# Two passes over the slices of a projection job: the 256-column chunk first, then the 512-column chunks

## The chip, the cores and the metric

One core of one Trainium2 chip. The metric is the device time of one execution in microseconds (us), the median over the runs of a kernel. TensorE is written PE, its weight loads PEld, VectorE DVE, ScalarE ACT, GpSimd POOL and SyncE SP.

## What is computed

Two layers of a diffusion backbone over 1024 latent tokens and 256 context tokens, in float32. Each layer forms one modulated stream `u = h * (1 + scale) + shift`, multiplies it by one wide input matrix `w_in` (1024 rows, 62 tiles of 128 columns), and feeds three mixers from the result:

```
p = u @ w_in                                   # q, k, v, gates, branch inputs
k = rope(rms_norm(k)); q = rope(rms_norm(q))   # attention over [context ; latent] keys
br_a = (attention(q, k, v) * silu(z_a)) @ w_pa
br_b = (s_b * dwconv3(s_c * s_h) * silu(z_s)) @ w_ps
hc   = silu(layer_norm(dwconv31(c_a * sigmoid(c_g)) + b))
br_c = (hc * silu(z_c)) @ w_pc + b_pc
merged = sigmoid(g_a) * br_a + sigmoid(g_b) * br_b + sigmoid(g_c) * br_c
h = layer_norm(alpha * h + gate * (merged @ w_o))
```

In the first layer latent and context tokens both go through everything (1280 tokens). In the second, the last, only k and v need the context tokens; all else is on 1024.

## The kernel before

Channels lie on the partitions and tokens along the free dimension. Every projection is cut into **jobs**: one job makes one tile of 128 output channels for all its tokens. It runs over K slices of 128 input channels (K = 8 for the input and output projections, K = 4 for the branch projections, the M jobs) and accumulates in PSUM. Its tokens are cut into chunks of 512 columns, and what is left: `chunks(1280)` is 512, 512, 256; `chunks(1024)` is 512, 512; `chunks(768)` is 512, 256. Float32 accuracy comes from splitting both operands into a high and a low part of type fp32r, so that each slice and chunk takes three products: high weight by high stream, low weight by high stream, high weight by low stream. All three are matmuls with a weight load of their own, issued at L830 in `products`. A slice of a 1280-token job is thus nine products: six of 512 columns, three of 256.

Two jobs are in flight, on two PSUM slots of three banks each (`SLOT`, by the parity of the job). A job waits at its start until its slot was read (`sfree`), at slice 0 and in the middle (k = 4 of 8) until POOL has split that half of its weight tile (`wsplit`, POOL L692 and L694), and tells ACT and DVE at its last product that it is done (`mm`).

All engines follow an order written out by hand. PE's is in the function `_(pe)` from L820. In it, some jobs carry a **hook**, `before_k(k)`, called ahead of slice k, in which PE waits for another engine or does a small piece of other work, in the places where its input was expected to be ready:

- Jobs 2 to 5 of a layer: `to_tokens` and `to_keys` turn k, q and v results from channels to tokens (transposes at L904, in three pieces of 512, 512 and 256 tokens on two alternating PSUM banks; a piece waits until the one two before it has been copied out). In layer 0, job 2 turns K at k = 1, 2, 3 and Q0 at k = 5, 6, 7 (`tokens_kq0_inside`); job 3 turns the rotated keys `kd` at k = 5, 6, 7; job 4 turns Q1 at k = 2, 3, 5; job 5 turns Q2 at k = 1, 2, 3 and Q3 at k = 4, 5, 6 (`tokens_q23_inside`). ACT copies a finished job out of PSUM (`evac`, L1291) and the turned pieces (L1298), squares them (L1308); DVE and POOL make the root mean squares and the rotation; DVE ends with `kd` (L1770).
- The last z_c job and M job 2: the sums for a layer norm on PE (`mean_inside`, `var_inside`, matmuls by a matrix of ones at L910).
- M job 8 waits ahead of slice k for tile k of the attention branch (`s_ya`; DVE makes the last tile's low part, L2006, while it works off M job 7). M job 16 waits likewise for the conformer branch (`s_yc`, DVE L2010, after M job 15).
- Output projection, second token group (768 tokens in layer 0): job 0 has a sum at k = 3 and job 2 one at k = 4 (`sums_inside`).
- Layer 1, jobs 0 and 1: the first 512 tokens of both are done ahead (`job_begun`), the other tokens in `job_ended`, whose hook waits ahead of slice k for tile k of the new stream (`s_u`, DVE L2101).

Jobs with one kind of chunk alone (all of layer 1 but job 5 and the end of job 0; the first token group of the output projection, which is cut by 512), the first two jobs of layer 0 (`first_jobs`), the 24 gate tiles (`gate_matmul`, L1018, spread over the attention) and the attention itself are not touched.

Of the kernel before, what the change touches and what calls it, by code (L numbers as in the profile page):

```python
# [14 lines left out]
KD = D // P  # L15
# [41 lines left out]
GRP = 512  # L57
# [27 lines left out]
def chunks(n):  # L85
    return [(c, min(512, n - c)) for c in range(0, n, 512)]
# [11 lines left out]
def group(l, g):  # L98

    return (0, GRP) if g == 0 else (GRP, TL[l] - GRP)  # L100
# [35 lines left out]
def wide(i):  # L136

    return W3 if I_M <= i < I_OUT else D


def tile_of(n):

    l = 0 if n < NJ else 1
    return l, n - J0[l]


def is_kept(n):

    l, i = tile_of(n)
    return l == DEPTH - 1 and i >= I_OUT + KD  # L150
# [6 lines left out]
def jobs_of(n):  # L157

    l, i = tile_of(n)
    return l * ((NJ - N_G) // 2) + (i - (N_G if i >= I_ZA else 0)) // 2 + 1  # L160
# [160 lines left out]
def build(nc, hT_in, cvec, wmod0, wmod, w8, w4, vecs, gains, rope, ident_in, outT):  # L321
    with ExitStack() as ctx:
        def sem(name):
            return ctx.enter_context(nc.semaphore(name))
# [8 lines left out]
        def at(name, shape, dt, offset):  # L333
            return nc.alloc_sbuf_tensor_at(name, shape, dt, offset=offset)
# [10 lines left out]
        Uh = at("Uh", [P, KD, TALL], F32R, rU)  # L345
        Ul = at("Ul", [P, KD, TALL], F32R, rU + HALF)
# [55 lines left out]
        def split_of(n):  # L402

            l, i = tile_of(n)
            j = (i - I_OUT) % KD
            if l == DEPTH - 1 and i >= I_OUT and j < len(keep):
                return okh[j], okl[j]
            return wh[n % 2], wl[n % 2]
# [60 lines left out]
        wsplit = [sem(f"w_split{i}") for i in range(2)]  # L469
# [350 lines left out]
        def _(pe):  # L820
            mmul = nc.tensor.matmul

            def products(n, T, k, hi, lo, first, last, which=(0, 1, 2), c0=0, s0=0):

                at = SLOT[n % 2] + s0
                w_hi, w_lo = split_of(n)
                for c, m in chunks(T):
                    for a in which:
                        w, x = ((w_hi, hi), (w_lo, hi), (w_hi, lo))[a]
                        ins = mmul(PS[:, at + c:at + c + m], w[:, k * P:(k + 1) * P], x[:, k, c0 + c:c0 + c + m],  # L830
                                   start=(first and a == 0), stop=(last and a == 2))
                return ins

            def job(n, T, hi, lo, before_k=None, c0=0):
                K = wide(tile_of(n)[1]) // P
                par = n % 2
                if jobs_of(n) > 1:
                    pe.wait_ge(sfree[par], jobs_of(n) - 1)
                for k in range(K):
                    if k % (K // 2) == 0 and not is_kept(n):  # L840
                        pe.wait_ge(wsplit[par], n // 2 * 2 + k // (K // 2) + 1)
                    if before_k is not None:
                        before_k(k)
                    ins = products(n, T, k, hi, lo, k == 0, k == K - 1, c0=c0)
                ins.then_inc(mm[par], 1)

            def first_jobs():

                def high(n, k):
                    if k % 4 == 0:  # L850
                        pe.wait_ge(wsplit[n], k // 4 + 1)
                    pe.wait_ge(s_ufp, k + 1)
                    products(n, TALL, k, Uh, Ul, k == 0, False, (0, 1))

                def low(n, k):
                    pe.wait_ge(s_u, k + 1)
                    return products(n, TALL, k, Uh, Ul, False, k == KD - 1, (2,))
# [30 lines left out]
            def job_ended(n, T, before_k):  # L888

                par = n % 2  # L890
                for k in range(KD):
                    before_k(k)
                    ins = products(n, T - GRP, k, Uh, Ul, k == 0, k == KD - 1, c0=GRP, s0=GRP)
                ins.then_inc(mm[par], 1)

            def piece_wait(f):
# [56 lines left out]
            for l in range(DEPTH):  # L953
                j0 = J0[l]
                T = TL[l]
# [35 lines left out]
                if l == 0:  # L991
                    first_jobs()
                    job(j0 + 2, T, Uh, Ul, tokens_kq0_inside)
                    job(j0 + 3, T, Uh, Ul, lambda k: k >= 5 and to_keys(k - 5))
                else:

                    pe.wait_ge(f_free, chunk_base(l) - 1)
                    job_begun(j0)
                    job_begun(j0 + 1)
                    pe.wait_ge(f_free, chunk_base(l))  # L1000
                    job_ended(j0, TALL, lambda k: pe.wait_ge(s_u, KD * 2 * l + k + 1))
                    job_ended(j0 + 1, T, tokens_inside(O_K, (3, 4, 6)))
                    job(j0 + 2, T, Uh, Ul, tokens_inside(O_Q0, (2, 3, 5)))
                    job(j0 + 3, T, Uh, Ul, keys_inside)
# [134 lines left out]
                for i in range(I_CONF + 1, I_ZC):  # L1139
                    turn, half = divmod(i - I_CONF - 1, 2)  # L1140
# [52 lines left out]
                c0, w = group(l, 0)  # L1193

                n0 = j0 + I_OUT
                for n, ks in ((n0, range(6)), (n0 + 1, (0, 1)), (n0, (6,)), (n0 + 1, (2, 3)), (n0, (7,)),
                              (n0 + 1, range(4, KD))):
                    par = n % 2
                    for k in ks:
# [5 lines left out]
                        ins = products(n, w, k, Mh[l], Ml[l], k == 0, k == KD - 1)  # L1205
# [4 lines left out]
                c0, w = group(l, 1)  # L1210
# [19 lines left out]
                else:  # L1230
# [8 lines left out]
                    for h, (x, m) in enumerate(halves(l)):  # L1239
# [3 lines left out]
                        for j in range(KD):  # L1243
                            pe.wait_ge(s_lsq, 20 * l + KW + KD * (1 + h) + j + 1)
                            ins = mmul(PS[:, at:at + m], ones[:], e[j % 4][:, c + x:c + x + m],
                                       start=(j == 0), stop=(j == KD - 1))
# [421 lines left out]
        def _(dve):  # L1668
# [67 lines left out]
            for l in range(DEPTH):  # L1736
# [107 lines left out]
                def o_out(un):  # L1844


                    t, g, _, _ = units[un]
                    dve.wait_ge(s_oc, ub + un + 1)
                    dst = qo[:, t, g * 4 * HD:(g + 1) * 4 * HD].rearrange("p (a q) -> p a q", q=P)
                    hi, lo = (x.rearrange("p (a b q) -> p a b q", a=2, b=2)  # L1850
                              for x in (PS[0:HD, O0:O0 + 512], ob[HD:P]))
                    for b in range(2):
                        ins = tt(dst[b * HD:(b + 1) * HD], hi[:, :, b], lo[:, :, b], ALU.add)
                    ins.then_inc(s_o, 1)
# [369 lines left out]
```

## Time and profile before

| | |
|---|---|
| median of 3 runs | 2627.98 us (2627.72 to 2629.91) |
| the profiled execution | 2628.96 us |
| its span, first to last instruction | 2627.2 us |
| busy: PE, PEld | 2585.7 us (98%), 2153.8 us (82%) |
| busy: DVE, POOL, ACT | 1761.6 us (67%), 1022.9 us (39%), 855.5 us (33%) |
| chain that ended last | PE 92%, DVE 4%, POOL 1%, ACT 1%, rest 2% |
| mean granted PE clock | 0.997 |

The profile is one execution, and times in its rows count from its first instruction. A row of the timeline or of the chain begins with its start and its length in us; then come engine, line, operation, and the tile written and read. PE's matmuls are pipelined: a row's length is the time from issue to drain and overlaps the next row's, so the pace is read from the distance between starts. What stands in brackets at the end of a row is the idle time of its engine before it and what ended that.

### The profile page before, as it was taken

To read this page: it belongs to the slowest core of one execution; us is meant where nothing else is said; L and a number is where in the kernel's file an instruction comes from. 1 tells how busy PE (TensorE), PEld (TensorE's weight loads), DVE (VectorE), ACT (ScalarE), POOL (GpSimd) and SP (SyncE) were. 2 spreads that over 40 slices of the span, in tenths; PEclk is the share of its full clock that TensorE was granted. 3 is DMA by queue.
4 is the path that set the end of the run, shared out by engine and by line. 5 is a ranking of instruction groups with operands and counts; after the bars stand their busy time and mean duration, and the time that the engine had idled before them with its cause. 6 is when DMAs were issued, how large, how long until landed. Compare 5 with 4: busy or idle time off the path is not lost.

```text
span 2627.2 us, 32561 instructions
## 1 busy us (share of the span) xinstructions
PE 2585.7 (98%) x13236; PEld 2153.8 (82%) x13236; DVE 1761.6 (67%) x1849; ACT 855.5 (33%) x1272; POOL 1022.9 (39%) x883
## 2 busy tenths in 40 slices
PE   7999999999999999999999999999999999999997
PEld 6888888888887888888888788888888888887886
DVE  4756666665219988846657855777773299885756
ACT  3334444444200000025314433555553000005324
POOL 3731121122234233334575763121214455554660
PEclk9999999999999999999999999999999999999999
DMA  6011111111265111124343422111112211114442
GB/s 276 33 67 43 49 51 41 43 49 51 77 220 191 40 36 38 41 69 158 129 153 130 159 77 72 37 45 37 45 37 93 75 51 51 48 44 141 143 131 88
DMA packets 75748, 220.48 MB, mean 84 GB/s; under 512 B 8528, under 2 KB 13904, under 8 KB 74576
## 3 DMA queue, kind: packets, MB, share of 16 engines
q1 hardware_dynamic: 55008, 181.95, 20.3%
q10 hardware_dynamic: 20592, 36.46, 3.7%
q8 instruction: 105, 1.72, 0.3%
q14 instruction: 43, 0.35, 0.0%
HBM read 173.29 MB, written 45.09 MB: 83 GB/s over the span
## 4 chain that ended last, share of the span: by engine, by line
PE 92%; DVE 4%; POOL 1%; ACT 1%; issue 1%; DMA 1%; ACTq 0%; SPq 0%; DVEq 0%; POOLq 0%
PE PS L830 51%; PE PS L1018 21%; PE PS L1059 6%; PE PS L1083 6%; PE PS L1070 5%; DVE e L1970 1%; POOL wl L694 1%; PE PS L925 1%; PE PS L910 1%; DVE Z L2090 0%; POOL wh L692 0%; PE PS L904 0%; DMA vec<-vecs 0%; PE PS L1046 0%; POOL rstd L736 0%
## 5 line engine op out<-in xcount | busy, mean ns | idle before, releaser
L692 POOL CAST wh<-wraw 128x512 fp32r<-128x512 f32 (+1 forms) x394 | 328.8, 835 | 929.0 <-PE PS L830 572.5
L830 PE MATMUL PS<-Uh,wh 128*128 128x512 f32 (+1 forms) x1536 | 573.7, 374 | 6.7 <-ACT Uh L1277 5.5
L694 POOL TENSOR_TENSOR wl<-wraw,wh 128x512 fp32r<-128x512 f32 (+1 forms) x394 | 567.0, 1439 | 31.5
L830 PE MATMUL PS<-Uh,wl 128*128 128x512 f32 (+1 forms) x1536 | 568.4, 370 | 0.0
L830 PE MATMUL PS<-Ul,wh 128*128 128x512 f32 (+1 forms) x1536 | 558.8, 368 | 0.0
L1905 DVE SCALAR_TENSOR_TENSOR cv<-hc,vec,cv 128x1024 f32<-128x1024 f32 x360 | 436.3, 1239 | 8.7
L1870 DVE TENSOR_TENSOR PTl<-PS,PTh 128x512 fp32r<-128x512 f32 x328 | 226.7, 691 | 241.1 <-ACT PTh L1396 239.7
L1018 PE MATMUL PS<-Uh,wh 128*128 128x512 f32 (+1 forms) x960 | 355.9, 371 | 5.2 <-ACT stgP L1583 4.2
L1018 PE MATMUL PS<-Uh,wl 128*128 128x512 f32 (+1 forms) x960 | 356.0, 371 | 0.0
L1018 PE MATMUL PS<-Ul,wh 128*128 128x512 f32 (+1 forms) x960 | 355.4, 370 | 0.0
L830 PEld LDWEIGHTS PS<-Uh,wh 128*128 128x128 f32 x1536 | 290.6, 189 | 63.8 <-issue 9.9
L1396 ACT ACTIVATE PTh<-PS 128x512 fp32r<-128x512 f32 x328 | 196.3, 599 | 432.6 <-PE PS L1070 431.7
L830 PEld LDWEIGHTS PS<-Uh,wl 128*128 128x128 f32 x1536 | 290.8, 189 | 49.1 <-issue 1.0
L830 PEld LDWEIGHTS PS<-Ul,wh 128*128 128x128 f32 x1536 | 288.0, 188 | 51.5 <-issue 1.2
L769 POOL CAST qT<-qT 64x1024 fp32r<-64x1024 f32 x36 | 37.9, 1054 | 505.4 <-DVE qT L1823 505.3
L1832 DVE TENSOR_REDUCE nm<-PS 128x1 f32<-128x1280 f32 (+1 forms) x144 | 195.5, 1363 | 36.4 <-PE PS L1059 34.8
L1018 PEld LDWEIGHTS PS<-Uh,wh 128*128 128x128 f32 x960 | 180.7, 188 | 40.7 <-issue 4.0
L1018 PEld LDWEIGHTS PS<-Ul,wh 128*128 128x128 f32 x960 | 180.7, 188 | 33.2
L1018 PEld LDWEIGHTS PS<-Uh,wl 128*128 128x128 f32 x960 | 180.7, 188 | 32.9
L1070 PE MATMUL PS<-ident,Pr 128*128 128x128 f32 x1312 | 196.4, 272 | 1.5 <-issue 0.8
L1070 PEld LDWEIGHTS PS<-ident,Pr 128*128 128x128 f32 x1312 | 161.2, 140 | 41.1 <-issue 2.3
L1059 PE MATMUL PS<-kT,qT 128*128 128x512 f32 (+1 forms) x800 | 185.0, 366 | 0.7 <-ACT Pr L1373 0.2
(171 smaller groups left out, 3767.2 us busy)
## 6 DMA issues: line engine op xcount, KB each, us to landing
wraw<-w SPq DMA_DIRECT2D x156, 512.0 KB, 3.5
graw<-stg ACTq DMA_DIRECT2D x88, 256.0 KB, 2.0
wmB<-wmod SPq DMA_DIRECT2D x32, 512.0 KB, 6.9
e<-graw SPq DMA_DIRECT2D x24, 640.0 KB, 3.9
wraw<-w SPq DMA_DIRECT2D x48, 256.0 KB, 4.1
e<-graw SPq DMA_DIRECT2D x24, 512.0 KB, 3.6
wmA<-wmod SPq DMA_DIRECT2D x8, 1024.0 KB, 17.3
hL<-hT_in SPq DMA_DIRECT2D x8, 640.0 KB, 19.9
```

The source lines that it names most:

```text
L692: nc.gpsimd.tensor_copy(hi[:, s], wraw[par][:, s]).then_inc(whi[par], 1)
L694: nc.gpsimd.tensor_tensor(lo[:, s], wraw[par][:, s], hi[:, s].bitcast(F32), ALU.subtract).then_inc(wsplit[par], 1)
L769: nc.gpsimd.tensor_copy(qT[un % 2][HD:P], qT[un % 2][0:HD].bitcast(F32)).then_inc(s_qd, 1)
L830: ins = mmul(PS[:, at + c:at + c + m], w[:, k * P:(k + 1) * P], x[:, k, c0 + c:c0 + c + m], start=(first and a == 0), stop=(last and a == 2))
L1018: ins = mmul(PS[:, FB[x % 2]:FB[x % 2] + m], w[n % 2][:, k * P:(k + 1) * P], u[:, k, c:c + m], start=(r == 0), stop=(r == 23))
L1059: ins = mmul(PS[:, s0 + c:s0 + c + m], qT[un % 2][:, a, h * P:(h + 1) * P], kT[:, g, k0 * P + c:k0 * P + c + m], start=(a == 0), stop=(a = ...
L1070: ins = nc.tensor.transpose(PS[:, PT0[bank] + h * P:PT0[bank] + (h + 1) * P], Pr[:, un % 2, h, kt * P:(kt + 1) * P], ident[:])
L1083: ins = mmul(PS[:, O0:O0 + 512], Vt[:, k0 + kt, g, :], x[b][:], start=(kt == 0 and a == 0), stop=(kt == nk - 1 and a == 1))
L1396: fn(PTh[(sb + step) % 3][:], PS[:, PT0[bank]:PT0[bank] + 512], ACT.Copy).then_inc(pt_hi[bank], 1)
L1832: nc.vector.reduce_max(nm[:, m:m + 1], PS[:, s0:s0 + nk * P], AX_X, negate=True).then_inc(s_nm, 1)
L1870: tt(PTl[b][:], PS[:, PT0[bank]:PT0[bank] + 512], PTh[b][:].bitcast(F32), ALU.subtract).then_inc(pt_free[bank], 1)
L1905: ins = stt(cv[:, i, c0:c0 + n], hc[:, i, CPAD * who + c0 + tap:CPAD * who + c0 + tap + n], vec[:, l, wt:wt + 1], cv[:, i, c0:c0 + n], ALU ...
```

## The change

A job goes over its slices in passes. `passes(T)` puts the chunks under 512 columns into a first pass and the chunks of 512 into a second; where there is one kind alone there is one pass. `products` takes the chunks of the pass. The waits for the weight halves and the hooks are made in the first pass only. The number, the shapes and the operands of the matmuls stay the same.

```diff
-            def products(n, T, k, hi, lo, first, last, which=(0, 1, 2), c0=0, s0=0):
+            def products(n, T, k, hi, lo, first, last, which=(0, 1, 2), c0=0, s0=0, part=None):
...
-                for c, m in chunks(T):
+                for c, m in chunks(T) if part is None else part:
...
+            def passes(T):
+
+                whole = [(c, m) for c, m in chunks(T) if m == 512]
+                rest = [(c, m) for c, m in chunks(T) if m < 512]
+                return [x for x in (rest, whole) if x]
+
             def job(n, T, hi, lo, before_k=None, c0=0):
...
-                for k in range(K):
-                    if k % (K // 2) == 0 and not is_kept(n):
-                        pe.wait_ge(wsplit[par], n // 2 * 2 + k // (K // 2) + 1)
-                    if before_k is not None:
-                        before_k(k)
-                    ins = products(n, T, k, hi, lo, k == 0, k == K - 1, c0=c0)
+                for turn, part in enumerate(passes(T)):
+                    for k in range(K):
+                        if turn == 0 and k % (K // 2) == 0 and not is_kept(n):
+                            pe.wait_ge(wsplit[par], n // 2 * 2 + k // (K // 2) + 1)
+                        if turn == 0 and before_k is not None:
+                            before_k(k)
+                        ins = products(n, T, k, hi, lo, k == 0, k == K - 1, c0=c0, part=part)
                 ins.then_inc(mm[par], 1)
...
             def job_ended(n, T, before_k):
...
-                for k in range(KD):
-                    before_k(k)
-                    ins = products(n, T - GRP, k, Uh, Ul, k == 0, k == KD - 1, c0=GRP, s0=GRP)
+                for turn, part in enumerate(passes(T - GRP)):
+                    for k in range(KD):
+                        if turn == 0:
+                            before_k(k)
+                        ins = products(n, T - GRP, k, Uh, Ul, k == 0, k == KD - 1, c0=GRP, s0=GRP, part=part)
                 ins.then_inc(mm[par], 1)
```

## Rows read from the trace of the kernel before

**Rows 1.** The page: span, and part 1, busy time by engine.

```profile
span 2627.2 us, 32561 instructions
PE 2585.7 (98%) x13236; PEld 2153.8 (82%) x13236; DVE 1761.6 (67%) x1849; ACT 855.5 (33%) x1272; POOL 1022.9 (39%) x883
```

**Rows 2.** Waits of PE: waiting line, releaser: us in total, times, longest.

```profile
PE PS L904 <- DVE kd L1770: 1.9, 1, 1.9
```

**Rows 3.** Chain in order of time: start, us, what; mixed chunks, then 512 alone.

```profile
880.82 267.95 PE PS L830 x1386
...
2028.92 340.29 PE PS L830 x1500
```

**Rows 4.** Timeline of PE, gate tiles: 512 columns after 256, then 256 alone.

```profile
681.30 0.40 PE L1018 MATMUL PS<-Uh,wh 128*128 128x512 f32 x1
...
682.68 0.39 PE L1083 MATMUL PS<-PTh,Vt 128*128 128x512 f32 x1
...
693.11 0.28 PE L1018 MATMUL PS<-Uh,wh 128*128 128x256 f32 x1
...
695.86 0.28 PE L1018 MATMUL PS<-Ul,wh 128*128 128x256 f32 x1
```

**Rows 5.** Timeline of POOL and DVE, second token group's first output job, layer 0.

```profile
1375.46 0.61 POOL L692 CAST wh<-wraw 128x512 fp32r<-128x512 f32 x1 [0.53 <-PE PS L830]
...
1379.08 1.28 POOL L694 TENSOR_TENSOR wl<-wraw,wh 128x512 fp32r<-128x512 f32 x1
```

**Rows 6.** Timeline of PE, layer 0: the first two hooks of job 2.

```profile
62.81 0.60 PE L904 MATMUL PS<-ident,fc 128*128 128x128 f32 x4
...
65.00 0.60 PE L904 MATMUL PS<-ident,fc 128*128 128x128 f32 x4
```

**Rows 7.** Timeline of ACT, layer 0, jobs 2 and 3.

```profile
67.60 0.39 ACT L1298 ACTIVATE raw<-PS 128x256 f32<-128x256 f32 x1 [1.37 <-PE PS L904]
...
69.20 1.22 ACT L1291 ACTIVATE fc<-PS 128x1280 f32<-128x1280 f32 x1
```

**Rows 8.** Timeline of DVE, layer 0, job 3.

```profile
86.08 1.78 DVE L1770 TENSOR_TENSOR kd<-qa,qb 128x1280 f32<-128x1280 f32 x1
...
89.50 1.39 DVE L1782 TENSOR_TENSOR kT<-PS,kT 64x512 fp32r<-64x512 f32 x2
```

**Rows 9.** Timeline of DVE, layer 0, from the end of M job 7.

```profile
1219.24 1.49 DVE L2025 TENSOR_TENSOR ACC<-PS,e 128x1280 f32<-128x1280 f32 x1 [1.89 <-PE PS L830]
1220.88 1.49 DVE L2006 TENSOR_TENSOR YAl<-e,YAh 128x1280 fp32r<-128x1280 f32 x1
```

**Rows 10.** Timeline of DVE, layer 0, from the end of M job 15.

```profile
1274.92 1.49 DVE L2027 TENSOR_TENSOR e<-PS,e 128x1280 f32<-128x1280 f32 x1 [1.89 <-ACT e L1513]
...
1278.08 1.91 DVE L2010 TENSOR_TENSOR Yl<-cv,Yh 128x1280 fp32r<-128x1280 f32 x1
```

**Rows 11.** Timeline of all engines, layer 0, the hooks of output jobs 0 and 2.

```profile
1378.65 1.13 PE L910 MATMUL PS<-e,ones 128*128 128x512 f32 x2 [0.20 <-DVEq L2073]
...
1395.52 1.76 DVE L2064 SCALAR_TENSOR_TENSOR Z<-e,e 128x768 f32<-128x768 f32 x1 [0.21 <-DVE e L1979]
...
1397.46 1.02 PE L910 MATMUL PS<-e,ones 128*128 128x512 f32 x2
```

**Rows 12.** Timeline of PE and DVE, layer 1, jobs 0 and 1.

```profile
1497.98 0.39 PE L830 MATMUL PS<-Uh,wh 128*128 128x512 f32 x1
...
1511.06 1.83 DVE L2101 TENSOR_TENSOR Ul<-e,Uh 128x768 fp32r<-128x768 f32 x2 [1.72 <-ACT Uh L1578]
```

**Rows 13.** Stretches: length, busy PE, PEld, DVE, ACT, POOL, granted clock, DMA share, GB/s.

```profile
50.40:53.80 3.40, 1.65 (x7) 1.27 (x8) 3.40 (x4) 2.61 (x3) 0.94 (x1) 1.00 0.00 0
53.80:57.20 3.40, 3.40 (x10) 2.75 (x10) 1.25 (x1) 0.00 (x0) 0.00 (x0) 0.50 0.00 0
57.20:2600.00 2542.80, 2529.35 (x12902) 2112.37 (x12901) 1719.63 (x1784) 821.95 (x1219) 1006.03 (x865) 1.00 0.23 79
84.50:87.90 3.40, 1.54 (x9) 1.12 (x7) 3.37 (x3) 0.00 (x0) 3.32 (x3) 1.00 0.00 0
```

## The prediction

> **What bounds the kernel now.** I read the page first: PE is busy for 2585.7 of 2627.2 us [rows 1]. What counts is then PE's pace and its waits. The list of PE's waits has one that touches this change: 1.9 us for the rotated keys `kd` in layer 0 [rows 2]. The chain in order of time gives the pace: 1386 products of mixed 1280-token jobs in 267.95 us, 154 slices of nine at 1.740 us each; 1500 products of 512 columns alone in 340.29 us, 0.2269 each [rows 3]. A timeline of the gate tiles shows what follows what: 24 products of 256 columns in a row, 23 steps from 693.11 to 695.86, 0.1196 each; and the first six of 512 columns after such a run, 681.30 to 682.68, 1.38 us, where six at the later pace take 1.36 [rows 4].
>
> **The gain.** Six wide and three narrow products at the pace that each width has alone make 1.361 + 0.359 = 1.720 us; the mixed slice takes 1.740. Going from narrow to wide costs about 0.02 us, once per slice before and once per job after. A 1280-token job of eight slices takes 8 x 1.740 = 13.92 us before and 24 x 0.1196 + 48 x 0.2269 + 0.02 = 13.78 after: 0.14 off. There are 37 such jobs (jobs 2 to 5 of layer 0, its 32 for z_a, the conformer and short branches and z_c, and job 5 of layer 1): 5.2 us. An M job leaves out three such changes of four, 0.06. The nine jobs of 768 tokens have only three wide products in a slice and so pay only part of each change; I take 0.06 as well. 33 jobs: 2.0 us. **Gain 7.2 us**, all of it on PE's path.
>
> The rows say that order matters: six wide products after narrow ones need 1.38 us, not 1.36 [rows 4]. By the Trainium skill, "TensorE: Matmul & The Clock Gate", section "Back-to-back issue gap", the gap between isolated matmuls follows from each one's own columns; order would then be worth nothing and the gain be zero. For this stream of weight loads and matmuls the trace disagrees with that, and I take the rows.
>
> **What is hidden.** A weight tile's second half is asked for 1.4 us into a job instead of 7. POOL starts on a tile when the job two before it ends, as at 1375.46, and has both halves by 1380.36, 4.9 us on [rows 5]; the job in between lasts 7 us or more, so both halves are there before the tile's own job begins. With that cover gone each job could wait up to 4.9 us. No DMA, nothing of SP's and nothing of POOL's queue is moved. The layer-norm hooks in the last z_c job and in M job 2 come up to 2 x 1.38 = 2.8 and 1.4 us earlier. No row here stands for their inputs; a gain is excluded, since PE does not wait there, and I take zero, as DVE forms these sums from tiles finished a job or more before.
>
> **The cost: hooks.** In the first pass a slice takes 3 x 0.12 = 0.36 us instead of 1.74, so a hook at slice k comes 1.38 x k earlier after its job's start. Where its input is made only from the end of the job before, PE now waits, and behind the wait stands the job's rest with its whole second pass (10.9 us, M jobs 5.4), so nothing fills the gap and ACT and DVE get the job's end that much later.
>
> *Layer 0, jobs 2 to 5.* Hooks were 2.19 us apart: a slice and 0.45 for four transposes [rows 6]. Job 2 starts at 62.81 - 1.74 = 61.07. The third K piece goes off at 61.07 + 3 x 0.36 + 2 x 0.45 = 63.05 and is read about 0.4 later, at 63.4 instead of 67.60. The ACT work behind it, the second copy among it, ended at 70.42 [rows 7], so now at 66.3. PE is at its k = 5 hook, which needs that copy, at 63.05 + 0.27 + 2 x 0.36 = 64.05: **wait 2.3**. Job 2 ends near 79.6. `kd` was ready at 87.86 [rows 8]; its chain also moves 4.2 earlier, to 83.7, as POOL and DVE had nothing else to do there. PE asks for it at 79.6 + 5 x 0.36 = 81.4: **wait 2.3**. The third key piece needs the bank that DVE frees with its second copy, at 89.50 + 1.39, 3.0 after `kd` [rows 8]: 86.7, PE is there at 85.3: **wait 1.4**. Job 4 waits for nothing. Job 5's last Q3 piece waits for ACT to copy Q3's first, behind a square of Q2: **wait 0.6**. Together 6.6, less the 1.9 that goes [rows 2]: **4.7**.
>
> *M job 8.* The last attention tile is ready at 1220.88 + 1.49 = 1222.37, 3.1 us after M job 7's end at 1219.2 [rows 9]. Before, PE asked at 3 x 1.74 = 5.2; now at 3 x 0.36 = 1.1: **2.1**. *M job 16.* The last conformer tile is ready at 1279.99, 5.1 us after the end of M job 15 at 1274.85 [rows 10]; PE had no wait, with 0.1 to spare. Now it asks at 1.1: **4.0**.
>
> *Output jobs, second group.* A mixed slice of 768 tokens takes about 1.04 us. Job 0's hook at k = 3 already waited 0.20 [rows 11]; it comes 3 x 0.68 = 2.0 earlier: **2.0** more. Job 2's at k = 4 was at 1397.46, its sum ready by 1395.52 [rows 11], 2.0 before; it comes 2.7 earlier: **0.6**.
>
> *Layer 1, the end of job 0.* From 1497.98, 48 products of 0.227 bring PE to 1508.95. The last two tiles are ready near 1512.0 and 1512.9 [rows 12]. PE asked for them at 1515.2 and later; now at 1511.1 and 0.4 after the first is there: 0.9 and 0.5, **1.4**.
>
> Sum of waits 4.7 + 2.1 + 4.0 + 2.6 + 1.4 = **14.8**. Less the gain: **+7.6 us**.
>
> **The clock.** In one stretch of 3.4 us in which PE waited and was busy for 1.65, the clock was still 1.00; in the next it was granted 0.50, the lower level, at which 3.4 us do the work of 1.7 [rows 13]. In another, with the 1.9-us wait for `kd`, PE was busy for 1.54, and no fall followed: from 57.2 to 2600 the mean is 1.00 [rows 13]. So a wait of about 2 us halves the clock sometimes, for 1.7 us each. Bounds: none of the five new waits of 2 us and more, 0, to all five, 8.5. I take two, the 4.0-us one and one of the others: 3.4. The Trainium skill, same page, section "Loop structure matters more than you think", says that a wait for data between bursts of matmuls lets the clock fall; the trace agrees for one of these two stretches.
>
> **Sum.** 7.6 + 3.4 = +11.0. The profiled execution took 2628.96 us, its span and 1.8 around it, 1.0 over the median of 2627.98; the change of 11.0, added to that median, gives **2639 us**.
>
> **Rivals.**
> *Faster.* If late inputs came as early as PE asks for them, only the gain is left: 2628 - 7.2 = 2620.8. For it: in jobs 2 to 5 the producers start earlier too. Against it: the tiles for M jobs 8 and 16 are made from the end of the job before [rows 9, 10], whatever PE does. It decides where the waits come to less than 7.2 us in all. Chance 0.05.
> *Within 0.2%.* PE leaves jobs 2 to 5 later, but keys and queries are ready earlier, and the start of the attention could give the 4.7 back, with no clock lost: 14.8 - 4.7 - 7.2 = +2.9, 2630.9. Against it: PE is busy 98% of the span [rows 1], so there is little waiting to give back. Chance 0.12.
> *The clock falls at every wait of 2 us.* 7.6 + 8.5 = +16.1, 2644.1. For it the stretch at 53.8, against it that at 84.5 [rows 13]. Chance 0.17.
> *Order is worth nothing*, each product keeping the pace that it has now in the mixed jobs: 14.8 + 3.4 = +18.2, 2646.2. Against it rows 4. Chance 0.04. The Trainium skill's gap rule, above, would have it so.
> *The forecast.* Chance 0.62.
>
> That the change does not do what it says I exclude: the diff issues the same products in another order.
>
> **Numbers.** 0.2%, 5.3 us, is about what a measurement of this kernel can tell from no change. The range, 2632 to 2645, holds the forecast with no clock lost (+7.6, less 3.6 for waits that come out shorter) and the clock rival; outside lie the faster rival, the middle one and the last, 0.21. Faster 0.05, within 0.2% 0.13 (the middle rival and a little of the forecast), slower 0.82.
>
> **What would show it.** Right: 1280-token jobs at 13.78 us where no hook is; new entries in PE's waits for DVE L2006, L2010, L1770 and L2101 of 2.1, 4.0, 2.3 and 1.4 us; M job 16 about 3.8 us longer. Wrong: no wait at M job 16, or a pace of 0.1196 that does not hold in the jobs.

## The result, and the profile after

The changed kernel takes 2637.92 us (median of 7 executions, 2635.70 to 2638.64) against 2629.32 (7, 2627.07 to 2630.05): ratio 1.0036, 95% interval 1.0026 to 1.0047 (the two medians alone give 1.0033). It is slower, by 8.6 us between the medians, where +11.0 had been forecast; 2637.92 lies 1.1 us under the predicted time. The profiled execution took 2637.92 us too, with a span of 2635.9 [against rows 1].

The page of the changed kernel, span and busy time by engine:

```profile
span 2635.9 us, 32561 instructions
PE 2580.7 (98%) x13236; PEld 2155.7 (82%) x13236; DVE 1753.6 (67%) x1849; ACT 855.1 (32%) x1272; POOL 1007.1 (38%) x883
```

As many products as before, and PE busy 5.0 us less (2585.7 in [rows 1]) in a span that is 8.7 longer: the products do go faster, and PE waits more. That the products go faster is seen in the chain in order of time (start, us, what):

```profile
785.75 13.77 PE PS L830 x72
...
881.00 262.53 PE PS L830 x1374
...
2038.43 340.29 PE PS L830 x1500
```

A whole 1280-token job of 72 products takes 13.77 us, where eight slices at the pace of [rows 3] took 13.92, and the stretch that stood there with 267.95 us for 1386 products now has 262.53 for 1374. Layer 1's 512-column stretch is what it was, 340.29.

PE's waits (waiting line, releaser: us in total, times, longest; lines behind the edit are 7 to 9 higher than before):

```profile
PE PS L830 <- DVE Yl L2019: 4.1, 1, 4.1
PE PS L919 <- DVEq L2082: 2.5, 2, 2.2
PE PS L913 <- ACTq L1302: 2.2, 1, 2.2
PE PS L830 <- DVE YAl L2015: 2.2, 1, 2.2
PE PS L919 <- issue: 1.7, 1, 1.7
...
PE PS L913 <- DVE kT L1791: 1.1, 1, 1.1
...
PE PS L830 <- DVE Ul L2110: 1.0, 2, 0.7
PE PS L913 <- ACT raw L1307: 0.9, 2, 0.5
```

From the top: M job 16 for the last conformer tile, output job 0 for a sum, job 2 for the second copy (ACT's, of job 1's result), M job 8 for the last attention tile, output job 2 for a sum (the row names no releaser), job 3 for the bank of the third key piece, the end of layer 1's job 0, and Q3 in job 5. Before, none of these releasers held PE at these lines for more than 0.5 us. The entry for `kd` [rows 2] is gone, which I had not foreseen.

The timeline of PE shows three of these places: job 2, the turned keys in job 3, and M job 16.

```profile
61.19 0.28 PE L830 MATMUL PS<-Ul,wh 128*128 128x256 f32 x1
63.69 0.66 PE L913 MATMUL PS<-ident,fc 128*128 128x128 f32 x4 [2.22 <-ACTq L1302]
...
80.20 0.60 PE L913 MATMUL PS<-ident,kd 128*128 128x128 f32 x4
...
83.00 0.41 PE L913 MATMUL PS<-ident,kd 128*128 128x128 f32 x2 [1.05 <-DVE kT L1791]
...
1274.43 0.28 PE L830 MATMUL PS<-Yl,wh 128*128 128x256 f32 x1
1278.80 0.39 PE L830 MATMUL PS<-Yh,wh 128*128 128x256 f32 x1 [4.08 <-DVE Yl L2019]
...
1280.39 0.63 PE L830 MATMUL PS<-Yh,wl 128*128 128x512 f32 x1
1280.81 0.63 PE L830 MATMUL PS<-Yl,wh 128*128 128x512 f32 x1
```

M job 16 is past three narrow slices by 1274.43 and stands until 1278.80 for its fourth tile; behind the wait its whole wide pass is still to be done. From 1279.96 on its wide products come 0.43 us apart instead of 0.23: the clock has fallen. The stretches of 3.4 us ahead of and behind the waits in job 2, M job 8, M job 16 and output job 0 (length; busy PE, PEld, DVE, ACT, POOL with instructions; granted clock; DMA share; GB/s):

```profile
61.35:64.76 3.41, 1.19 (x10) 1.07 (x10) 1.66 (x2) 2.62 (x3) 2.00 (x3) 1.00 0.38 126
64.77:68.17 3.40, 3.40 (x16) 3.11 (x15) 0.32 (x1) 2.46 (x4) 3.40 (x2) 0.50 0.27 104
1276.50:1279.90 3.40, 1.10 (x6) 1.03 (x7) 2.21 (x2) 0.72 (x1) 0.89 (x1) 1.00 0.68 261
1279.92:1283.32 3.40, 3.40 (x9) 2.63 (x8) 0.00 (x0) 0.53 (x1) 0.00 (x0) 0.50 0.00 0
1378.90:1382.30 3.40, 1.48 (x11) 1.21 (x9) 2.14 (x2) 0.69 (x1) 2.79 (x4) 1.00 0.66 233
1382.32:1385.72 3.40, 3.12 (x8) 2.08 (x9) 0.50 (x2) 0.60 (x1) 1.90 (x2) 0.50 0.23 58
1215.80:1219.20 3.40, 1.30 (x11) 1.06 (x9) 2.98 (x3) 3.37 (x3) 2.87 (x4) 1.00 0.17 23
1219.30:1222.70 3.40, 3.40 (x17) 2.87 (x18) 1.84 (x1) 1.83 (x3) 0.49 (x1) 1.00 0.60 240
```

Three times PE waits for part of a stretch and the clock of the next is 0.50, the lower level; in M job 8, after a wait as long as those in job 2 and output job 0 (2.2 us), it stays at 1.00.

The next table cuts four profiled executions at the instants at which ACT or DVE takes a job's result. "All waits filled" and "hooks placed by pass" are two of the experiments below; in the first of them the clock did not fall at these waits.

| stage, us | before | changed | all waits filled | hooks placed by pass |
|---|---|---|---|---|
| layer 0, jobs 1 and 2 | 19.61 | 23.49 | 21.91 | 19.77 |
| job 3 | 17.12 | 16.11 | 17.50 | 14.78 |
| job 4 | 15.00 | 14.87 | 14.86 | 14.99 |
| job 5 | 16.13 | 17.27 | 17.27 | 16.20 |
| three z_a jobs | 41.76 | 41.34 | 41.34 | 41.34 |
| M job 8 | 6.96 | 9.31 | 9.31 | 6.93 |
| M jobs 9 to 15 | 48.72 | 48.30 | 48.30 | 48.31 |
| M job 16 | 7.18 | 12.84 | 11.28 | 7.18 |
| output, second group, job 0 | 9.71 | 13.14 | 11.70 | 9.32 |
| output job 2 | 8.46 | 10.30 | 10.32 | 8.38 |
| layer 1, end of job 0 | 72.14 | 73.63 | 73.73 | 72.15 |

Up to the end of job 0, which the change does not touch, the changed execution was 2.7 us quicker (55.12 against 57.77). The clock falls at another place there: over the eleven executions profiled here, in kernels that are alike up to this point, the time lies between 57.1 and 57.9 us in the six whose clock fell between 52 and 58 us, and between 54.7 and 55.9 in the five others. From there on the changed one is 11.4 us longer.

### The profile page after: what moved, and what is told of

Same layout as the page of the kernel before. It is cut to its first block, busy times and chain, and to the rows that moved or that the text cites. A ratio compares the mean times of both kernels' runs of the same rounds, so it can differ in the third digit from the quotient of the medians.

```text
span 2635.9 us, 32561 instructions
## 1 busy us (share of the span) xinstructions
PE 2580.7 (98%) x13236; PEld 2155.7 (82%) x13236; DVE 1753.6 (67%) x1849; ACT 855.1 (32%) x1272; POOL 1007.1 (38%) x883
## 3 DMA queue, kind: packets, MB, share of 16 engines
q8 instruction: 105, 1.72, 0.3%
## 4 chain that ended last, share of the span: by engine, by line
PE 93%; DVE 3%; ACT 1%; POOL 1%; DMA 1%; issue 1%; ACTq 0%; SPq 0%; DVEq 0%; POOLq 0%
PE PS L830 52%; PE PS L1027 21%; PE PS L1068 6%; PE PS L1092 6%; PE PS L1079 5%; POOL wl L694 1%; PE PS L919 1%; DVE e L1979 1%; PE PS L934 1%; PE PS L913 1%; POOL wh L692 0%; DMA vec<-vecs 0%; DMA wmB<-wmod 0%; PE PS L1055 0%; ACT Z L1664 0%
## 5 line engine op out<-in xcount | busy, mean ns | idle before, releaser
L692 POOL CAST wh<-wraw 128x512 fp32r<-128x512 f32 (+1 forms) x394 | 322.8, 819 | 964.1 <-PE PS L830 605.8
L830 PE MATMUL PS<-Uh,wh 128*128 128x512 f32 (+1 forms) x1536 | 572.1, 373 | 8.5 <-ACT Uh L1286 6.3
L694 POOL TENSOR_TENSOR wl<-wraw,wh 128x512 fp32r<-128x512 f32 (+1 forms) x394 | 559.8, 1421 | 31.6
L830 PE MATMUL PS<-Uh,wl 128*128 128x512 f32 (+1 forms) x1536 | 565.2, 368 | 0.0
L830 PE MATMUL PS<-Ul,wh 128*128 128x512 f32 (+1 forms) x1536 | 558.4, 368 | 0.0
L830 PEld LDWEIGHTS PS<-Uh,wh 128*128 128x128 f32 x1536 | 290.9, 189 | 62.1 <-issue 9.9
L830 PEld LDWEIGHTS PS<-Uh,wl 128*128 128x128 f32 x1536 | 290.8, 189 | 48.0 <-issue 1.0
L830 PEld LDWEIGHTS PS<-Ul,wh 128*128 128x128 f32 x1536 | 288.6, 189 | 49.0 <-issue 1.2
```

The costliest lines, as they stand in the source:

```text
L692: nc.gpsimd.tensor_copy(hi[:, s], wraw[par][:, s]).then_inc(whi[par], 1)
L694: nc.gpsimd.tensor_tensor(lo[:, s], wraw[par][:, s], hi[:, s].bitcast(F32), ALU.subtract).then_inc(wsplit[par], 1)
```

## The experiments

The theory was the prediction's: products in runs of one width are worth some 7 us, and hooks that are reached sooner than their inputs cost more, of which some is clock. The rivals: that order is worth nothing, that the same two come to another sum, or that the clock decides and not the waits.

**Two passes only in the 52 jobs without a hook** (31 of 1280 tokens ahead of the M jobs, 21 of the 24 M jobs):

```diff
-                for turn, part in enumerate(passes(T)):
+                for turn, part in enumerate(passes(T) if before_k is None else [None]):
...
-                for turn, part in enumerate(passes(T - GRP)):
+                for turn, part in enumerate([None]):
```

> Two passes only in the 52 jobs of layer 0 without a hook (31 of eight slices, 21 of four); every job with a hook goes over its slices once, as before. Theory (order is worth 0.14 us per job of eight slices and 0.06 per job of four, and all of the loss comes from hooks that ask too early): 31 x 0.14 + 21 x 0.06 = 5.6 us under the kernel before, 0.9979, and 0.9946 of the changed kernel; no new entry among PE's waits. Rival (order is worth nothing, the pace of each width is what it is): within 1 us of the kernel before.

Measured: 2620.85 us (median of 8) against 2627.95 (18), ratio 0.998, interval 0.9969 to 0.999. The three z_a jobs take 41.34, M jobs 9 to 15 48.30, as in the changed kernel, and PE's waits at the hooks are those of before. It is faster: the gain is real, and without the hooks nothing stands against it. An order worth nothing is out.

**Its counterpart, two passes only in the jobs with a hook:**

```diff
-                for turn, part in enumerate(passes(T)):
+                for turn, part in enumerate(passes(T) if before_k is not None else [None]):
```

> The counterpart: two passes only in the jobs with a hook, the 52 others in one. Theory: the loss alone, the changed kernel's 8.6 plus the 5.6 that the unhooked jobs give back, so 14 us over the kernel before, 1.0054, with the same waits as in the changed kernel (about 4.1 at M job 16, 2.2 each at M job 8, at job 2 and at output job 0). Rival (the passes themselves cost something in every job): under 9 us over.

Measured: 2642.71 (5), ratio 1.006, interval 1.0047 to 1.0072. The two parts, 0.998 and 1.006, add up to the change's 1.0036 within their intervals. What the change loses lies in jobs with hooks. Here the clock fell behind M job 8 too, after a wait of 2.1 us.

**Filler products ahead of three waits of the changed kernel**, into a bank that is free there, so that PE has work while it would wait (job 2 eight, M job 16 sixteen, output job 0 eight; they are added work, and nothing reads them):

```diff
+            def filler(bank, count, x):
+                for _ in range(count):
+                    mmul(PS[:, bank:bank + 512], wh[0][:, 0:P], x[:, 0, 0:512], start=True, stop=True)
...
+                        if k == 5:
+                            piece_wait(3)
+                            filler(TB[1], 8, Uh)
...
+                            if l == 0 and k == 3:
+                                filler(TB[0], 16, Yh)
...
+                                filler(TB[f % 2], 8, Mh[l])
```

> The changed kernel with extra products into a free PSUM bank, nobody reads them: 8 of 512 columns ahead of the wait in job 2 at k = 5, 16 in M job 16 at k = 3, 8 in output job 0 at k = 3, each set shorter than the wait. It adds work that the reference does not have. Theory (the fall of the clock after these three waits costs up to 1.7 us each, on top of the waits): the granted clock stays at 1.00 there, M job 16 and output job 0 lose about 1.7 us each against the changed kernel, and the whole is 3.5 to 5 us shorter, ratio to it 0.9981 to 0.9987. Rival (what looks like the clock is a part of the wait): the same time as the changed kernel, within 1 us, or longer by what the products add.

Measured: 2638.55 (5), ratio 1.0038, interval 1.0026 to 1.0051. In the total the expectation fell: no gain. In the three stages it held: 21.92, 11.24 and 11.70 us against 23.49, 12.84 and 13.14, some 1.5 each, with the clock at 1.00. Of the 4.6 us, 3.0 were given back in two places. Behind the unfilled wait of M job 8 the clock fell here (10.90 us where the changed kernel's profiled execution took 9.31), and in job 3 PE, now sooner there, waits for `kd`:

```profile
PE PS L830 <- DVE YAl L2029: 2.2, 1, 2.2
...
PE PS L917 <- DVE kT L1805: 1.4, 1, 1.4
...
PE PS L917 <- DVE kd L1793: 0.8, 1, 0.8
```

So the missing `kd` wait of the changed kernel was in part an effect of the lost clock in job 2: a late PE finds its input ready. This is why all five waits were filled later. The profiled execution also lost clock once near its end (0.50 from 2617.1 to 2620.5 us), where that of the changed kernel did not.

**The wide pass first:**

```diff
-                return [x for x in (rest, whole) if x]
+                return [x for x in (whole, rest) if x]
```

> Both passes in the other order: the 512-column chunks first, with the hooks, then the 256-column one. A slice of the first pass is 1.36 us instead of 0.36, so a hook comes 0.38 x k earlier than before the change instead of 1.38 x k. Theory (the gain is the order, the loss is the early hooks): gain 7.2 again; M job 8 asks at 4.1 us for what is there at 3.1, no wait; M job 16 asks at 4.1 for 5.1, wait 1.0; output job 0 wait about 1.1, jobs 2 to 5 about 0.5 net, layer 1 none, no fall of the clock: about 4 us under the kernel before, 0.9983. Rival (the narrow pass is what costs, wherever it stands): as the changed kernel, 1.0036.

Measured: 2627.20 (11), ratio 0.9997, interval 0.9988 to 1.0006: no difference from before, where some 4 us less were expected. The jobs without a hook gain the same (41.34 for the three), M job 16 takes 8.24 and output job 0 10.75, 1.06 and 1.04 more than before, as expected. The miss is in layer 0: jobs 2 to 5 lose 2.4 us in place of 0.5. PE's waits there, and elsewhere:

```profile
PE PS L913 <- DVE kd L1779: 2.2, 1, 2.2
...
PE PS L830 <- DVE Yl L2019: 1.6, 2, 1.1
PE PS L919 <- DVEq L2082: 1.6, 2, 1.3
```

and the products behind the wait for `kd`:

```profile
83.82 0.66 PE L913 MATMUL PS<-ident,kd 128*128 128x128 f32 x4 [2.21 <-DVE kd L1779]
...
84.96 0.63 PE L830 MATMUL PS<-Ul,wh 128*128 128x512 f32 x1
85.39 0.63 PE L830 MATMUL PS<-Uh,wh 128*128 128x512 f32 x1
```

The wait for `kd` is little longer than the 1.9 of [rows 2], but the clock falls behind it (0.43 us from one wide product to the next), which it did not behind the old one [rows 13]. That is some 1.6 of the 2.4 us. Output job 2 loses 0.6 besides. The rest of the miss I did not trace. Between the two orders of the passes the medians differ by some 10 us: a wide slice of 1.36 us brings the hooks only 0.38 sooner each, where a narrow one of 0.36 brings them 1.38, and the clock fell behind one wait instead of three.

**Two passes everywhere, each hook in the pass where its input is ready** (job 2 turns K in the narrow pass and Q0 in the wide one, jobs 3 to 5 turn in the wide pass, the output sums stand at slice 1 of the wide pass; M jobs 8 and 16 and the end of layer 1's job 0 keep one pass):

```diff
-            def job(n, T, hi, lo, before_k=None, c0=0):
+            def job(n, T, hi, lo, before_k=None, c0=0, late=None, once=False):
...
-                for turn, part in enumerate(passes(T)):
+                order = [None] if once else passes(T)
+                for turn, part in enumerate(order):
...
+                        if turn == len(order) - 1 and late is not None:
+                            late(k)
...
-                    job(j0 + 2, T, Uh, Ul, tokens_kq0_inside)
-                    job(j0 + 3, T, Uh, Ul, lambda k: k >= 5 and to_keys(k - 5))
+                    job(j0 + 2, T, Uh, Ul, tokens_k_inside, late=tokens_q0_inside)
+                    job(j0 + 3, T, Uh, Ul, late=lambda k: k >= 5 and to_keys(k - 5))
...
```

> Two passes in every mixed job but three (M jobs 8 and 16, and the end of job 0 in layer 1, which go once), with the hooks placed by pass: in job 2 K is turned in the narrow pass and Q0 in the wide one, in jobs 3 to 5 all turning is in the wide pass, and output jobs 0 and 2 have their sums at slice 1 of the wide pass. Theory (the gain is the order, the loss only where a hook stands): 37 x 0.14 + 22 x 0.06 + 8 x 0.06 = 7.0 us of gain, and the wait for the rotated keys goes, 1.9, with the 0.2 at output job 0: 9 us under the kernel before, 0.9966; no wait of 1 us or more among those of jobs 2 to 5, and the clock stays up there. Rival (the narrow pass in jobs 2 to 5 is itself late for some input, so part comes back as another wait): 5 to 7 us under, as the kernel with two passes in unhooked jobs.

Measured: 2619.55 (5) against 2628.46 (17), ratio 0.9967, interval 0.9955 to 0.998, as expected. It beats the kernel before and the changed one. None of the new waits is left, nor the old one for `kd`; PE comes to the keys without an idle bracket:

```profile
86.75 0.39 PE L830 MATMUL PS<-Ul,wh 128*128 128x512 f32 x1
86.98 0.60 PE L916 MATMUL PS<-ident,kd 128*128 128x128 f32 x4
```

Job 3 takes 14.78 us in place of 17.12. Turning K in the narrow pass starts the key chain sooner, turning the keys in the wide pass asks for them later. The passes that cost 8.6 us thus give 8.9, by where the hooks stand in them and with three jobs left in the old order.

**Passes over half the slices at a time, in the jobs without a hook:**

```diff
-                for turn, part in enumerate(passes(T)):
-                    for k in range(K):
...
+                parts = passes(T) if before_k is None else [None]
+                for half in range(2):
+                    for turn, part in enumerate(parts):
+                        for k in range(half * K // 2, (half + 1) * K // 2):
...
```

> In the jobs without a hook the passes go over four (M jobs: two) slices at a time: narrow, wide, narrow, wide; hooked jobs as before the change. Theory (0.02 us per change from narrow to wide): two changes per job instead of eight or four, 0.12 off a job of eight slices and 0.04 off one of four; the three jobs between the first and the last z_a job, 41.76 us before and 41.34 with whole passes, take 41.41; in all 31 x 0.12 + 21 x 0.04 = 4.6 us under the kernel before, 0.9983. Rival (what helps is one long run of narrow products, or the weight's use, not the number of changes): the three jobs take 41.6 or more.

Measured: 2624.23 (11), ratio 0.9983, interval 0.9974 to 0.9992. The three z_a jobs take 41.40 against 41.34: one more change from narrow to wide in each costs 0.06 / 3 = 0.02 us, the price that the prediction took from [rows 4].

**Each of the three parts over all chunks, so that a width changes three times in a slice:**

```diff
-                for turn, part in enumerate(passes(T)):
+                for turn, part in enumerate([None]):
...
+                        if before_k is None:
+                            for a in (0, 1, 2):
+                                ins = products(n, T, k, hi, lo, k == 0, k == K - 1, (a,), c0=c0)
+                            continue
...
```

> In the jobs without a hook a slice goes part by part over the three chunks (512, 512, 256, three times), so that it has three changes from narrow to wide instead of one; hooked jobs as before the change. Theory with a flat price of 0.02 us per change: the three z_a jobs take 41.76 + 3 x 8 x 0.04 = 42.7 us, and the whole is 13 us over the kernel before. Theory with a price that is spread over the wide products behind a narrow one, as their steps show it (234, 236, 228, 232, 231, 227 ns where 227 is the pace, and 113 for the first narrow one, 119 and 120 for the others): a part is 234 + 236 + 113, a slice 1.749, the three jobs 42.0 and the whole 3 us over. Rival (changes cost nothing, the gain comes from elsewhere): 41.76 and the time of the kernel before.

Measured: 2636.90 (7), ratio 1.0029, interval 1.0017 to 1.004. The three z_a jobs take 42.24, between what a price per change and a price spread over the products would give. A timeline of PE in another job without a hook (each row one part of a slice: 512, 512 and 256 columns):

```profile
1001.12 0.75 PE L830 MATMUL PS<-Uh,wl 128*128 128x512 f32 x3
1001.70 0.75 PE L830 MATMUL PS<-Ul,wh 128*128 128x512 f32 x3
1002.29 0.75 PE L830 MATMUL PS<-Uh,wh 128*128 128x512 f32 x3
```

A part takes (1002.29 - 1001.12) / 2 = 0.585 us, a slice 1.755; at the paces of each width alone it would be 1.720, and in the order of before it is 1.740 [rows 3]. Three changes cost 0.035, not 0.06. The price depends on more than the number of changes; what it is made of stays open, as in this order three products in a row also share their weight, which no run separates from the widths. Order matters all the same: by the Trainium skill, "TensorE: Matmul & The Clock Gate", section "Back-to-back issue gap", the gap of an isolated matmul follows from its own columns, and three orders of the same nine products here take 1.755, 1.740 and 1.72. This stream does not keep to that formula for isolated matmuls, and the measurement decides.

**All five waits of the changed kernel filled** (M job 8 with eight products, output job 2 with six, besides those above), **beside the changed kernel itself** on the same chip:

```diff
+                            if l == 0 and k == 3:
+                                filler(TB[0], 8, YAh[l])
...
+                                filler(TB[f % 2], 6, Mh[l])
```

> The changed kernel with extra products, which the reference does not have and nobody reads, ahead of all five long waits: as in the kernel with three filled, and 8 of 512 columns in M job 8 at k = 3 and 6 in output job 2 at k = 4. Theory (a fall of the clock costs 1.6 us, and falls where a long wait is left empty): no stretch at 0.50 between the start and the last layer norm; M job 8 at 9.3 us as in the changed kernel, M job 16 at 11.2, output job 0 at 11.7; 2 to 4 us under the changed kernel, as its keys' wait comes back by up to 1. Rival (the products only move the fall, or hold up the engines that are waited for): no shorter than the changed kernel.

The changed kernel again, with no edit:

> The changed kernel again, unaltered, beside the filled one and on its chip: 1.0036 of the kernel before as measured first, with its clock at 0.50 after three or four of the long waits.

Measured: 2636.29 (6) filled, ratio 1.0033, interval 1.002 to 1.0045; 2639.12 (5) unfilled, ratio 1.0044, interval 1.0031 to 1.0056. The 2.8 us between the medians are what was expected. The two intervals overlap, though every filled run (2636.74 at most) is under every unfilled one (2636.97 at least); the stages say it more surely. In the unfilled one the clock fell behind the waits of M job 8 and, as before, job 2 and M job 16, and not in output job 0:

```profile
1215.80:1219.10 3.30, 1.20 (x10) 0.99 (x8) 2.99 (x3) 3.27 (x3) 2.87 (x4) 1.00 0.14 23
1219.16:1222.56 3.40, 3.40 (x10) 2.82 (x11) 1.87 (x1) 1.83 (x3) 0.52 (x1) 0.50 0.62 240
```

In the filled one it fell nowhere before PE's last product, and M job 16 goes through its wait at full pace (line 842 is the filler):

```profile
1274.34 3.81 PE L842 MATMUL PS<-Yh,wh 128*128 128x512 f32 x16
1278.60 0.39 PE L830 MATMUL PS<-Yh,wh 128*128 128x256 f32 x1 [0.45 <-DVE Yl L2040]
...
1280.46 0.39 PE L830 MATMUL PS<-Yh,wh 128*128 128x512 f32 x1
1280.68 0.40 PE L830 MATMUL PS<-Yh,wl 128*128 128x512 f32 x1
```

By stage the filler takes off 1.56 (job 2: 23.47 to 21.91), 1.57 (M job 8: 10.88 to 9.31) and 1.55 us (M job 16: 12.83 to 11.28), and 1.40 comes back in job 3, where `kd` and the bank are late again (16.10 to 17.50). Even filled the kernel is slower than before by 0.33%: the waits decide, the clock adds to them.

## Why the prediction was right, and where it was off

**The gain: right.** 13.77 us for a 72-product job (13.78 predicted), 41.76 - 41.34 = 0.42 for three, 48.72 - 48.30 = 0.42 for seven M jobs, 0.14 and 0.06 each. In the jobs without a hook alone, it makes the kernel faster. The weight halves cost nothing: PE's wait for POOL's `wl` at L830 is 1.0 us in all, 1.3 before, both late in layer 1. The layer-norm hooks in the last z_c job and in M job 2 show no wait, as assumed.

**Jobs 2 to 5 of layer 0: right in size, but by luck.** The second copy: 2.2 (2.3 predicted); key bank 1.1 (1.4); Q3 0.9 (0.6). The step that failed is "its chain also moves 4.2 earlier, to 83.7", and with it the 2.3 for `kd`: measured none. The reason given for it, that POOL and DVE had nothing else to do there, does not hold: before, POOL split a weight tile beside the last steps. DVE's and POOL's rows show why the keys came sooner than a shift of the old chain (the first row is from the kernel before):

```profile
84.14 1.90 DVE L1766 TENSOR_TENSOR qb<-qn,e 128x640 f32<-128x640 f32 x1
...
76.16 0.81 DVE L1774 TENSOR_TENSOR qb<-qn,e 128x640 f32<-128x640 f32 x1
76.89 0.81 DVE L1775 TENSOR_TENSOR qb<-qn,e 128x640 f32<-128x640 f32 x1
77.74 1.49 DVE L1779 TENSOR_TENSOR kd<-qa,qb 128x1280 f32<-128x1280 f32 x1
78.70 0.99 POOL L692 CAST wh<-wraw 128x512 fp32r<-128x512 f32 x1 [3.82 <-PE PS L830]
```

`kd` is ready at 79.23. ACT read the third K piece at 60.8, so the chain takes 18.4 us; before, from 67.60 [rows 7] to 87.86 [rows 8], 20.3. Its last steps took 1.23, 1.90 and 1.78 us before, beside that split, which began at 81.67; now POOL waits for the late end of job 2 until 78.70, and they run all but alone (0.81, 0.81 and 1.49). The Trainium skill, "GPSIMD Engine Reference", section "1. Specifications", says that VectorE and GpSimd share their way to SBUF; the trace agrees with these durations. With the hooks placed by pass the split runs beside those steps again (1.23, 1.91 and 1.78), and `kd` comes 4.2 us sooner after the end of job 0 than before, as the prediction had it. The other part is PE, which comes later by the clock lost in job 2: where no clock was lost the wait was 0.8. In all, jobs 2 to 5 cost 71.74 - 67.86 = 3.9 us, of which the clock is 1.6 less the 1.4 that it saves in job 3; the forecast had 4.7 less 0.6 of gain, with 2.3 for a wait that did not come.

**M jobs 8 and 16, end of layer 1's job 0: right.** 2.2 and 4.1 (2.1 and 4.0), and 1.5 by the stage (1.4; the list of PE's waits has 1.0 of it). DVE makes the last conformer tile from the end of M job 15, as in [rows 10], whatever PE does:

```profile
1273.68 1.49 DVE L2036 TENSOR_TENSOR e<-PS,e 128x1280 f32<-128x1280 f32 x1 [1.83 <-PE PS L830]
1275.32 1.49 DVE L2044 TENSOR_TENSOR ACC<-ACC,e 128x1280 f32<-128x1280 f32 x1
1276.85 1.90 DVE L2019 TENSOR_TENSOR Yl<-cv,Yh 128x1280 fp32r<-128x1280 f32 x1
```

**Output jobs.** Job 0: 2.2 in all, 2.0 more than before, as predicted. Job 2: 1.7 where 0.6 was predicted, a term too small. The last two adds of its sum are one row in DVE's timeline, first before, then in the changed kernel:

```profile
1393.61 1.70 DVE L1979 TENSOR_TENSOR e<-e,e 128x512 f32<-128x512 f32 x2
...
1401.04 2.76 DVE L1988 TENSOR_TENSOR e<-e,e 128x512 f32<-128x512 f32 x2
```

They took 1.70 before and 2.76 now. The prediction shifted the hook and left the sum's own time as it was; and its own rows give 2.7 - 1.9 = 0.8 for the shift alone. Why the adds take longer stays open. POOL's split of a weight tile runs beside them both times (from 1393.56 before, from 1400.93 now). The eleven profiled executions fall into two kinds: where the first step of the split takes 1.20 us the adds take 1.70 (three), where it takes 0.61 to 0.66 they take 2.76 to 2.80 (eight), the kernel with two passes only in the jobs without a hook among them, in which this job is as before. Another wait, 0.4 for ACT in a later output job, is gone, so the jobs together wait 0.7 more than the 2.6 of the forecast.

**The clock.** I took two falls of 1.7; the profiled executions of the changed kernel had three each, of some 1.55. The bounds, none and five, held. That a wait of 2 us lowers the clock only sometimes held as well: in the profiled executions that left the wait unfilled it fell three times of four at M job 8, once of three at output job 0, and three times of three at job 2 and at M job 16.

**The sum** was 7.6 + 3.4 = 11.0. By stage, behind the end of job 0, the changed kernel's profiled execution lost 11.4 us, the one of the repeat 11.6. The filled one, in which no clock was lost, lost 7.7, where the forecast without its clock term was 7.6. That these agree so well is in part luck: there the wait for `kd` is 1.5 us under its forecast, and output job 2 takes 1.9 us more than before where 0.5 had been forecast; and unfilled, the clock fell once more than assumed. The medians, 8.6 and 11.3 over those of before, hold the start as well, which differs between executions by more than the 2.4 us between forecast and result; what moves the clock's fall there was not tried. The rivals: "faster" needs waits under 7.2 us, and they are twice that; "within 0.2%" needs the attention to start as early as before, and the four jobs ahead of it lost 3.9 us that the stage behind them (585.22 before, 585.01 after) does not return; "the clock falls at every wait" had five, against three; "order is worth nothing" fell with the first experiment.

## What to carry to other kernels

A reordered loop moves every wait inside it: ask, for each, when its input is made and from what event, and how much sooner the queue now arrives. Here 70 jobs gain 7 us, and ten new waits with the clock lost behind three of them cost more than twice that; with the hooks moved to the pass in which their inputs are ready, and three jobs left in one pass, the reordering is 0.33% faster than before. Where a wait can't be moved, leave that job in its old order, and count in what a stalled TensorE loses of its clock (here some 1.55 us each time that it fell).

## What was not expected of the hardware

The price of changing the width was not one constant per change: one more in a job cost 0.02 us, three in each slice 0.035 together, in an order in which the weights follow each other differently too.

A lost clock hid a wait: filling the wait in job 2 saved 1.56 us there and gave 1.40 back in the next job, where PE then came ahead of its input. What a stall costs shows in full only where the next input is in time.

After waits of one length (2.2 us), in the same kernel at the same place (M job 8), the granted clock of the next 3.4 us was 1.00 in one execution and 0.50 in another. Waits as short as these lower the clock in some executions only, so a profile shows one draw of that cost.
